# Hybrid encoder step on one core: one portion of the top-k search left out of two units, and the norms of the output stage cut in halves

## The chip, the cores and the metric

The kernel runs on 1 core of one Trainium2 chip. The metric is device microseconds (us) of one execution, start to end; several executions are timed and the median counts. Besides these, one execution was profiled, and all rows below come from it.

## The reference, cut to what matters

One step of an encoder with two layers over 1024 prompt frames (eight tiles of 128 rows) and eight requests of 16 frames (together one more tile, number 8, called `ST_`). Each layer does, in float32:

```python
p = split_proj(rmsnorm(x, g_norm[l]) @ w_in[l])
o_a = dsa_prompt(...)     # A: attention over the top-k keys that an indexer scores
o_b = fox_prompt(...)     # B: causal attention with decays
o_c = band_prompt(...)    # C: attention within a band, learned bias
o_m = mem_attend(...)     # M: attention into 256 memory tokens
x = x + merge(p, o_a, o_b, o_c, o_m, w_out[l])   # gates, concat, @ w_out
```

with rmsnorm(x, g) = x * rsqrt(mean(x*x) + eps) * g, and one last rmsnorm behind the second layer. Branch A needs, for every query row, the k-th largest of its indexer scores.

## The kernel before, in words

One function, `program_order` (from line 155), writes the whole program out as one list of steps; then every engine walks that list and issues its own part of each step, in that order. So the place of a step in the list sets its place in the queue of each engine.

**Units.** A layer projects the nine tiles through chunks of the weights: B1, B2 (queries and keys, values and gates of B), C1, C2, M1, A2, and at the end O0, O1 (the two halves of `w_out`). One chunk of one tile, as (C1, 6), is a unit: `project` (line 252) emits its TensorE matmuls in pieces (steps `Pp` and `P`) and slips other work between them. The attention of a tile or of a pair of requests is a pack, as (B,4,0,2) or, for requests, (B,s3,3,1); a branch has four packs of requests, s0 to s3. Packs go through a pipe of two: `advance` (193) emits scores on TensorE (`S`), reciprocals of sums (`Z`), the transposes of the probabilities (`T`) and, on VectorE, the logits (`L`, line 1884); `settle` (241) takes the oldest pack out and emits its product with the values (`V`; VectorE multiplies it by the gate, line 1916). Where the pack taken out is the last one of a branch's requests, `settle` also emits `R`: TensorE gathers the four packs into one tile in a PSUM buffer of `psT` (line 1360), and VectorE multiplies that by the gates (line 1922) and so frees the buffer. Step `GT` of the next unit transposes the result. `psT` has two buffers, taken in turn by `R`, by `T` (one or two each) and by `GT`.

**The search.** The k-th score is found bit by bit: 33 rounds, all on VectorE. Round i is a `bit` step (three small operations, lines 1798 to 1808, then a count over the three strips of `FIRST`, line 1607) and a `rest` step (counts over the four strips of `REST`); then `equals`, `ranks` and `mask` make the masks of each strip. `select(time)` (178) adds `time` to a budget and emits steps of the search while the budget is above zero, each taking its planned cost off it. `project` calls it twice for a unit (four times where a unit takes two packs), each time with that share of `pace`, which is all the planned cost over the number of units from (B1, 0) to (M1, 5). The steps of A may come only when the search is done (line 202).

**The output stage.** `multiply` (420) handles a pair of tiles p and one half of `w_out` as seven products `G` 0 to 6 of a fast matrix scheme: TensorE needs a `psX` buffer for each (two, in turn), and VectorE adds each product to one or two tiles of the residual (line 1716) and so frees the buffer. Finished tiles get their norm: step `norm`, called from `normalize` (407) after `G` 1 and `G` 3 or before a unit of tile 8. ScalarE sums the squares and takes the root (1411, 1413), VectorE takes the reciprocal (1645) and writes x * rstd * gain over 1024 columns in one operation (1650), whose end sets `normed`. Then the tile is transposed (`turn`) for the next layer, or, behind the last layer, SyncE stores it (`y`, line 1049) and loads another tile of the residual into its place (955). GpSimd forms some sums of rows meanwhile (`Sh` 2 and 3, line 2044). Norms at the start of layer 1 and of the memory tiles go another way, and the last norm of tile 8 has a path of its own (1625 to 1631).

Of the kernel before, what the change touches and what calls it, by code (L numbers as in the profile page):

```python
# [19 lines left out]
ALU = mybir.AluOpType  # L20
# [3 lines left out]
D = 1024  # L24
# [3 lines left out]
ST_ = NT  # L28
# [6 lines left out]
PAIRS = R // 2  # L35
# [65 lines left out]
def is_sample(pack):  # L101
    return isinstance(pack[1], str)
# [47 lines left out]
def program_order():  # L150
# [6 lines left out]
    pipe = [None, None]  # L157
# [13 lines left out]
    def emit(*s, ahead=0):  # L171
        o.append((layer[0] + ahead, s))
# [5 lines left out]
    def select(time):  # L178
        spare[0] += time
        while rounds and spare[0] > 0:  # L180
            x = rounds.pop(0)
            emit("K", x)
            spare[0] -= cost(x)
# [34 lines left out]
    def exponentials():  # L218

        while to_exp:  # L220
            emit("E", *to_exp.pop(0))
# [14 lines left out]
    def operands():  # L236
        turn_units()
        if gather:
            emit("GT", gather.pop())

    def settle():

        odd_heads()
        exponentials()
        old = pipe.pop()
        if pipe[1]:
            emit("V", pipe[1])
        if old and is_sample(old) and old[2] == PAIRS - 1:
            emit("R", old[0])
            gather.append(old[0])  # L250

    def project(c, t, two_packs=False):

        time = pace[0] / (4 if two_packs else 2)
        select(time)
        if two_packs:
            emit("Pp", c, t, 0, 1)
            operands()
            emit("Pp", c, t, 1, 3)
            odd_heads()  # L260
            select(time)
            add_sums(2)
            emit("Pp", c, t, 3, 4)
            settle()
            advance(queue.pop(0) if queue else None)
            select(time)
            emit("Pp", c, t, 4, 5)
            operands()
            emit("Pp", c, t, 5, 7)
        else:  # L270
            emit("Pp", c, t, 0, 2)
            operands()
            emit("Pp", c, t, 2, 5)
        odd_heads()
        select(time)
        add_sums(2)
        emit("P", c, t)
        if c == "A2":
            to_turn.append((c, t))
        elif c in ("C1", "M1") and t == ST_:  # L280
            emit("Q", (c[0], "s0", 0, 1))
# [25 lines left out]
    for l in range(DEPTH):  # L307
        layer[0] = l
        last = l == DEPTH - 1
# [92 lines left out]
                queue.append(("A", f"s{j}", j, 1))  # L402

        outs = [("O0", 0), ("O0", 1), ("O1", 0), ("O1", 1), ("O0", 2), ("O1", 2), ("O0", 3), ("O0", ST_), ("O1", 3), ("O1", ST_)]
        to_norm, normed = [], []

        def normalize():
            if to_norm:
                t = to_norm.pop(0)
                emit("norm", t, ahead=1)  # L410
                if last:
                    emit("y", t, ahead=1)
                else:
                    normed.append(t)

        def turn_normed():
            if normed:
# [2 lines left out]
        def multiply(c, p):  # L420

            for n in range(7):
                emit("G", c, p, n)
                add_sums(1)
                if n == 1:
                    operands()
                if n == 3:
                    odd_heads()
                if n in (1, 3):
                    normalize()  # L430
                if n >= 5:
                    turn_normed()
            if c == "O1" and p < 2:
                for i in range(4):
                    emit("Sh", p + 2, i)
# [195 lines left out]
def encoder(nc, d):  # L631
# [3 lines left out]
    with ExitStack() as ctx:  # L635
# [25 lines left out]
        gain = gate[:, 0:4, :].rearrange("p a b -> p (a b)")  # L661
# [27 lines left out]
        rstd = sb("rstd", 3, NORMS)  # L689
# [31 lines left out]
        for l, s in order:  # L721
            k = s[0]
# [45 lines left out]
        normed = Signal(sem("tile_normed"), norms)  # L768
# [140 lines left out]
        def normed_place(l, n):  # L909

            return work[:, 3, :] if 0 < l < DEPTH and n == ST_ else tile_of(l, n)[1]

        def tile_of(l, n):

            u = (l, ("m", n)) if n > ST_ else (l, ("x", n)) if l == 0 else (l - 1, ("r", n))
            return u, xt[xt_slot[u]]
# [651 lines left out]
        def _(dve):  # L1568
            v = nc.vector
# [41 lines left out]
            for l, s in order:  # L1611
                NOW[0] = l
                k = s[0]
# [4 lines left out]
                elif k == "half":  # L1618
                    n = s[1]
                    _, src = tile_of(l, n)  # L1620
# [3 lines left out]
                elif k == "norm" and (l, s[1]) == (DEPTH, ST_):  # L1624
                    n = s[1]
                    _, src = tile_of(l, n)
# [4 lines left out]
                                           in1=gain[:, 512:D], op0=ALU.mult, op1=ALU.mult).then_inc(normed.sem, 1)  # L1631
                elif k == "norm":
                    n = s[1]
# [10 lines left out]
                    u, src = tile_of(l, n)  # L1644
                    v.reciprocal(rstd[:, 2, n:n + 1], rstd[:, 1, n:n + 1])
                    dve.drain()
                    if u[1][0] == "r" and l < DEPTH and n != ST_:
                        dve.wait_ge(*x_saved[n].on("O0", l - 1))
                        dve.wait_ge(*x_saved[n].on("O1", l - 1))
                    v.scalar_tensor_tensor(out=normed_place(l, n), in0=src, scalar=rstd[:, 2, n:n + 1],  # L1650
                                           in1=gain, op0=ALU.mult, op1=ALU.mult).then_inc(normed.sem, 1)
                elif k == "turn":
                    n = s[1]
                    if comes_turned(l, n):
# [3 lines left out]
                    else:  # L1658
                        dve.wait_ge(*S.fill(s).on(s))
                        src = S.ap(s)[:, 4 * P:8 * P].rearrange("p (b c) -> p b c", b=4)  # L1660
                        v.tensor_copy(turned_tile(n, 4), src).then_inc(S.empty(s).sem, 1)
                    dve.drain().then_inc(h_dve.sem, 1)
                elif k == "P" and (l, s[1:]) in worked.upto:
                    c, t = s[1:]
# [42 lines left out]
                elif k == "G":  # L1707

                    c, p, n = s[1:]
# [12 lines left out]
                elif k == "P" and s[1][0] == "O":  # L1722

                    c, t = s[1:]
# [15 lines left out]
                elif k == "ip":  # L1740
                    _, t, h = s
# [74 lines left out]
                elif k == "K":  # L1816

                    t = s[1][1]
# [503 lines left out]
```

## Time and profile before

| | |
|---|---|
| runs | 1676.73, 1676.39, 1676.5 us; median 1676.5 us |
| the profiled execution's own time | 1673.46 us |
| its span (first to last instruction) | 1671.7 us |
| mean granted TensorE clock | 0.999 |
| instructions | 28349 |
| busy: TensorE, VectorE, ScalarE, GpSimd | 99%, 65%, 37%, 17% of the span |

Between span and time lie 1.8 us that no instruction fills. Of the rows, "[2.12 <-DVE gate L1922]" at the end of one means that the engine sat idle for 2.12 us before it, until VectorE's operation of line 1922 on `gate` was done. PE is TensorE, DVE VectorE, ACT ScalarE, POOL GpSimd, SP SyncE. An operation's duration can overlap the next one's start a little, so steps from start to start are used where sums matter.

### The profile page before, as it was taken

The page shows a single profiled execution, that of the slowest core. Times are in us where ns is not written, and L with a number is a line of the kernel's source. Part 1 is how long each engine was busy: PE and PEld are TensorE (multiplying, and loading weights), DVE is VectorE, ACT ScalarE, POOL GpSimd, SP SyncE. Part 2 cuts the span into 40 slices and gives each one's busy share as a digit, 9 for nine tenths or more (in the row PEclk, how much of TensorE's full clock was granted, in tenths as well). Part 3 has the DMA queues.
Part 4 walks back from the last instruction along what each step waited for, and adds up shares of the span by engine and source line. Part 5 has one row for each costly group of instructions (what it writes and reads, how often), then busy time and mean ns, then how long its engine had stood idle before and what let it go on. Part 6 is the DMA issues. An engine that isn't in the chain of part 4 may idle for free.

```text
span 1671.7 us, 28349 instructions
## 1 busy us (share of the span) xinstructions
PE 1646.8 (99%) x9815; PEld 1113.6 (67%) x9815; DVE 1092.6 (65%) x2849; ACT 624.0 (37%) x1509; POOL 280.9 (17%) x476
## 2 busy tenths in 40 slices
PE   9999999999999999999999999999999999999998
PEld 4466666766668755688754766666666787556885
DVE  4747888788878433655445288887888783347454
ACT  3632333423344445432134323343333434554311
POOL 1233322100010020023021423220000010201210
PEclk9999999999999999999999999999999999999999
DMA  9443324122132341202251523341233133412031
GB/s 339 159 172 101 130 96 144 40 78 94 64 134 96 95 128 53 82 28 89 102 179 50 172 79 130 93 145 42 79 111 104 73 111 103 123 35 83 1 101 63
DMA packets 46381, 171.32 MB, mean 102 GB/s; under 512 B 11472, under 2 KB 11952, under 8 KB 43040
## 3 DMA queue, kind: packets, MB, share of 16 engines
q1 hardware_dynamic: 29632, 130.68, 23.1%
q0 software_dynamic: 16608, 38.83, 7.1%
q8 instruction: 80, 1.31, 0.3%
q14 instruction: 61, 0.50, 0.1%
HBM read 141.83 MB, written 30.73 MB: 103 GB/s over the span
## 4 chain that ended last, share of the span: by engine, by line
PE 73%; DVE 20%; issue 3%; ACT 1%; DVEq 1%; POOL 1%; ACTq 1%
PE psX L1148 39%; DVE lower L1607 13%; PE psX L1177 10%; PE psT L1061 7%; PE psX L1351 6%; PE psS L1284 5%; DVE work L1884 3%; PE psS L1204 2%; PE psX L1061 1%; ACT gate L1411 1%; DVE gate L1687 1%; PE psX L1326 0%; PE psS L1260 0%; PE psS L1061 0%; PE psS L1253 0%
## 5 line engine op out<-in xcount | busy, mean ns | idle before, releaser
L1148 PE MATMUL psX<-wring,hT 128*128 128x512 f32 (+2 forms) x1504 | 604.5, 545 | 0.0
L1607 DVE TENSOR_SCALAR_CACHE_REDUCE lower<-sc,thr 128x640 uint8<-128x640 f32 (+5 forms) x462 | 407.2, 933 | 17.4 <-issue 9.4
L1148 PEld LDWEIGHTS psX<-wring,hT 128*128 128x128 f32 x1504 | 271.4, 190 | 217.7 <-issue 210.0
L1148 PE MATMUL psX<-hT,wring 128*128 128x256 f32 (+1 forms) x1600 | 327.8, 359 | 0.0
L1548 ACT COPY work<-psT 128x512 f32<-128x512 f32 (+2 forms) x352 | 157.1, 487 | 411.4 <-PE psT L1061 411.1
L1148 PEld LDWEIGHTS psX<-hT,wring 128*128 128x128 f32 x1600 | 274.1, 190 | 31.1 <-issue 2.0
L1539 ACT ACTIVATE work<-work,stat 128x256 f32<-128x256 f32 (+7 forms) x288 | 199.4, 693 | 119.6 <-DVEq L1887 103.3
L1061 PEld LDWEIGHTS psT<-con,work 128*128 128x128 f32 x1080 | 121.8, 141 | 73.7 <-issue 53.5
L1061 PE MATMUL psT<-con,work 128*128 128x128 f32 x1080 | 159.1, 279 | 9.0 <-DVE gate L1922 9.0
L1884 DVE CUSTOM_DVE_ANT_0 work<-psS,bias 128x640 f32<-128x640 f32 (+7 forms) x120 | 86.2, 718 | 37.2 <-issue 22.9
L1932 POOL DMA_DIRECT2D scratch_oscr<-gate x54 | 30.6, 567 | 356.9 <-DVEq L1918 304.9
L1284 PE MATMUL psS<-kv,qT 64*128 64x512 f32 (+3 forms) x384 | 69.9, 482 | 1.5 <-DVE stat L1884 1.5
L1884 DVE CUSTOM_DVE_ANT_0 work<-psS,sc 128x384 f32<-128x384 f32 (+5 forms) x48 | 42.8, 891 | 39.8 <-PE psT L1061 34.9
L1351 PE MATMUL psX<-work,kv 128*64 128x128 f32 x1056 | 68.2, 277 | 0.0
L1351 PEld LDWEIGHTS psX<-work,kv 128*64 128x64 f32 x1056 | 56.7, 137 | 12.8 <-issue 12.3
L1177 PE MATMUL psX<-wring,hT 128*128 128x256 f32 x256 | 58.1, 380 | 0.0
L1716 DVE TENSOR_TENSOR kv<-psX,kv 128x256 f32<-128x256 f32 (+1 forms) x70 | 37.0, 535 | 29.6 <-PE psX L1177 28.7
L1716 DVE TENSOR_TENSOR xr<-psX,xr 128x256 f32<-128x256 f32 (+1 forms) x70 | 36.9, 535 | 28.0 <-PE psX L1177 27.0
L1530 ACT ACTIVATE work<-psS 128x640 f32<-128x640 f32 (+5 forms) x52 | 39.1, 752 | 42.4 <-PE psS L1204 25.8
L1539 ACT ACTIVATION_READ_ACCUMULATOR work<-work,stat 128x1 f32 x288 | 53.7, 187 | 0.0
L1916 DVE TENSOR_TENSOR gate<-psX,gate 128x256 f32<-128x256 f32 (+1 forms) x64 | 22.9, 358 | 46.1 <-ACTq L1556 39.4
L1284 PEld LDWEIGHTS psS<-kv,qT 64*128 64x128 f32 x384 | 32.7, 186 | 30.4 <-issue 24.7
(283 smaller groups left out, 1902.6 us busy)
## 6 DMA issues: line engine op xcount, KB each, us to landing
wring<-in_w SPq DMA_DIRECT2D x16, 2048.0 KB, 8.5
cache<-in_kB SPq DMA_DIRECT2D x16, 512.0 KB, 5.7
cache<-in_vB SPq DMA_DIRECT2D x16, 512.0 KB, 4.8
cache<-in_kC SPq DMA_DIRECT2D x16, 512.0 KB, 6.7
cache<-in_vC SPq DMA_DIRECT2D x16, 512.0 KB, 4.8
scratch_oscr<-gate POOLq DMA_DIRECT2D x54, 128.0 KB, 2.0
hT<-scratch_oscr SPq DMA_DIRECT2D x18, 384.0 KB, 3.0
kv<-in_x SPq DMA_DIRECT2D x9, 512.0 KB, 5.5
```

Of the source, the lines that this page charges most:

```text
L1061: return pe.transpose(out, src, ident)
L1148: mm = pe.matmul(out, lhs, rhs, start=(kt == 0), stop=(kt == KT - 1))
L1177: mm = pe.matmul(X.ap(s)[:, 0:W], lhs[:, kt, :], rhs[:, kt, :], start=(kt == 0), stop=(kt == KT // 2 - 1))
L1204: mm = pe.matmul(S.ap(u)[:, c0:c1], qT[half, h // 2, t * P:(t + 1) * P], kA[half, 0, c0:c1], start=True, stop=True)
L1284: mm = pe.matmul(S.ap((s, hp))[:, at + c0:at + c1], q[half, :], keys[half, k0 + c0:k0 + c1], start=True, stop=True)
L1351: mm = pe.matmul(o[64 * hp:64 * hp + 64, i // 2 * P:(i // 2 + 1) * P], v, turned_buf(hp)[:, at:at + P], start=(b == 0), stop=(b == len(kb) ...
L1530: nc.scalar.activation(index_buf(l, s)[:, 0:L], S.ap(s)[:, 0:L], ACT.Relu).then_inc(S.empty(s).sem, 1)
L1539: nc.scalar.activation(x, x, ACT.Exp, scale=-1.0, bias=stats(p)[:, 0, i:i + 1], accum_out=stats(p)[:, 1, i:i + 1]).then_inc(probs.sem, 1)
L1548: nc.scalar.copy(turned_buf(hp)[:, 512 * g:512 * g + w], T.ap(u)[:, 0:w]).then_inc(T.empty(u).sem, 1)
L1607: v.tensor_scalar(lower[:, at:at + STRIP_L[t]], sc[:, o], thr[:, n:n + 1], 0.0, ALU.is_lt, ALU.add, accum_out=below[:, n:n + 1])
L1716: last = v.tensor_tensor(x, X.ap(s)[:, 0:W].unsqueeze(1).to_broadcast([P, c1 - c0, W]), x, ALU.add)
L1884: last = v.tensor_tensor_reduce(dst, src, b_, -1.0, -NEG, ALU.add, ALU.min, nm)
```

## The change

The second portion of the search is left out of a unit whose `settle` will emit `R`. The budget isn't raised there either, so every later step of the search moves. In the output stage a norm becomes two steps: `norm` takes the reciprocal and the first 512 columns, `norm2` the other 512, followed by a drain that sets `normed`; in `multiply`, `norm` stands after `G` 1 or 3 and `norm2` after `G` 2 or 4. Elsewhere the two stand together.

```diff
+    def gathers_next():
+
+        old = pipe[-1]
+        return old and is_sample(old) and old[2] == PAIRS - 1
+
     def settle():
 
         odd_heads()
         exponentials()
+        gathers = gathers_next()
         old = pipe.pop()
         if pipe[1]:
             emit("V", pipe[1])
-        if old and is_sample(old) and old[2] == PAIRS - 1:
+        if gathers:
             emit("R", old[0])
             gather.append(old[0])
@@ project
         odd_heads()
-        select(time)
+        if not gathers_next():
+            select(time)
         add_sums(2)
         emit("P", c, t)
@@ output stage
-        to_norm, normed = [], []
-
-        def normalize():
+        to_norm, half_done, normed = [], [], []
+
+        def begin_norm():
             if to_norm:
-                t = to_norm.pop(0)
-                emit("norm", t, ahead=1)
+                half_done.append(to_norm.pop(0))
+                emit("norm", half_done[0], ahead=1)
+
+        def end_norm():
+            if half_done:
+                t = half_done.pop()
+                if not (last and t == ST_):
+                    emit("norm2", t, ahead=1)
                 if last:
                     emit("y", t, ahead=1)
                 else:
                     normed.append(t)
+
+        def normalize():
+            begin_norm()
+            end_norm()
@@ multiply
                 if n in (1, 3):
-                    normalize()
+                    begin_norm()
+                if n in (2, 4):
+                    end_norm()
@@ VectorE
-                    v.scalar_tensor_tensor(out=normed_place(l, n), in0=src, scalar=rstd[:, 2, n:n + 1],
-                                           in1=gain, op0=ALU.mult, op1=ALU.mult).then_inc(normed.sem, 1)
+                    v.scalar_tensor_tensor(out=normed_place(l, n)[:, 0:512], in0=src[:, 0:512], scalar=rstd[:, 2, n:n + 1],
+                                           in1=gain[:, 0:512], op0=ALU.mult, op1=ALU.mult)
+                elif k == "norm2":
+                    n = s[1]
+                    _, src = tile_of(l, n)
+                    v.scalar_tensor_tensor(out=normed_place(l, n)[:, 512:D], in0=src[:, 512:D], scalar=rstd[:, 2, n:n + 1],
+                                           in1=gain[:, 512:D], op0=ALU.mult, op1=ALU.mult)
+                    dve.drain().then_inc(normed.sem, 1)
```

## Rows read from the trace of the kernel before

**Rows 1.** The page, part 1: busy time, share of span, instructions.

```profile
PE 1646.8 (99%) x9815; PEld 1113.6 (67%) x9815; DVE 1092.6 (65%) x2849; ACT 624.0 (37%) x1509; POOL 280.9 (17%) x476
```

**Rows 2.** Waits of TensorE, whole span: engine line <- releaser: us, times, longest.

```profile
PE psT L1061 <- DVE gate L1922: 9.0, 4, 2.5
PE psX L1177 <- DVE kv L1716: 2.2, 2, 1.1
PE psX L1177 <- DVE xr L1716: 2.1, 4, 1.0
```

**Rows 3.** Timeline of TensorE near the gathering of B, layer 1: start, length, what.

```profile
249.51 0.64 PE L1360 MATMUL psT<-om,con 128*32 128x128 f32 x16
...
251.57 0.66 PE L1061 MATMUL psT<-con,work 128*128 128x128 f32 x4
254.35 0.33 PE L1061 MATMUL psT<-con,work 128*128 128x128 f32 x1 [2.12 <-DVE gate L1922]
```

**Rows 4.** Timeline of VectorE there: `rest` of round 11, then `V` and `R`.

```profile
249.79 0.88 DVE L1607 TENSOR_SCALAR_CACHE_REDUCE lower<-sc,thr 128x640 uint8<-128x640 f32 x1 [0.15 <-issue]
...
253.10 0.29 DVE L1916 TENSOR_TENSOR gate<-psX,gate 128x128 f32<-128x128 f32 x1
253.87 0.42 DVE L1922 TENSOR_TENSOR gate<-psT,gate 128x256 f32<-128x256 f32 x1 [0.49 <-issue]
```

**Rows 5.** The same for C, layer 1, both engines.

```profile
449.80 0.33 PE L1061 MATMUL psT<-con,work 128*128 128x128 f32 x1 [2.54 <-DVE gate L1922]
...
444.97 0.17 DVE L1798 TENSOR_TENSOR over<-below,con 128x7 int32<-128x7 f32 x1
...
448.00 0.74 DVE L1607 TENSOR_SCALAR_CACHE_REDUCE lower<-sc,thr 128x512 uint8<-128x512 f32 x1
```

**Rows 6.** Busy by stretch (units M1, layer 1), and VectorE's first long idle time there.

```profile
500.00:560.00 60.00, 60.00 (x437) 48.31 (x436) 43.88 (x102) 24.84 (x67) 4.94 (x10) 1.00 0.25 89
...
554.48 0.42 DVE L1916 TENSOR_TENSOR gate<-psX,gate 128x256 f32<-128x256 f32 x1 [2.89 <-ACTq L1556]
```

**Rows 7.** Timeline of TensorE in the output stages: the products that waited, and two that didn't.

```profile
767.53 1.99 PE L1177 MATMUL psX<-wring,om 128*128 128x256 f32 x8 [0.34 <-DVE xr L1716]
...
779.88 1.97 PE L1177 MATMUL psX<-qT,mK 128*128 128x256 f32 x8 [0.38 <-DVE xr L1716]
...
1597.64 1.99 PE L1177 MATMUL psX<-wring,om 128*128 128x256 f32 x8 [1.15 <-DVE kv L1716]
...
1609.76 1.97 PE L1177 MATMUL psX<-qT,mK 128*128 128x256 f32 x8 [1.01 <-DVE kv L1716]
1611.56 1.89 PE L1177 MATMUL psX<-cache,hT 128*128 128x256 f32 x8
1613.29 1.89 PE L1177 MATMUL psX<-wring,bias 128*128 128x256 f32 x8
...
1634.47 1.97 PE L1177 MATMUL psX<-qT,sc 128*128 128x256 f32 x8 [0.31 <-DVE xr L1716]
```

**Rows 8.** Norms on VectorE: one line's durations (ns min/median/max), then its timeline, and GpSimd's.

```profile
L1650 DVE SCALAR_TENSOR_TENSOR xr<-xr,rstd,gate x7: 1284/1284/2322, 760.3 to 1662.6; 128x1024 f32<-128x1024 f32 x7
...
777.78 1.62 DVE L1650 SCALAR_TENSOR_TENSOR kv<-kv,rstd,gate 128x1024 f32<-128x1024 f32 x1
...
1606.95 2.32 DVE L1650 SCALAR_TENSOR_TENSOR xr<-xr,rstd,gate 128x1024 f32<-128x1024 f32 x1
...
1667.86 0.75 DVE L1630 SCALAR_TENSOR_TENSOR kv<-kv,rstd,gate 128x512 f32<-128x512 f32 x1
...
778.50 2.04 POOL L2044 TENSOR_TENSOR om<-hT,lower 128x512 f32<-128x512 f32 x1 [0.18 <-issue]
...
1606.93 1.26 POOL L2044 TENSOR_TENSOR om<-hT,lower 128x512 f32<-128x512 f32 x1 [0.18 <-issue]
```

**Rows 9.** SyncE's load behind the first store of `y`, and VectorE's first use of it.

```profile
1594.41 0.32 SPq L955 DMA_DIRECT2D kv<-scratch_xres  x1
...
1605.94 0.68 DVE L1716 TENSOR_TENSOR kv<-psX,kv 128x512 f32<-128x512 f32 x1
```

## The prediction, made blind

> **What bounds the kernel.** Read the page's busy shares first: TensorE is busy for 99% of the span, 1646.8 of 1671.7 us [rows 1]. Nothing that only relieves VectorE can pay unless TensorE was waiting for it, and all idle time of TensorE together is 24.9 us. So the second view is the list of TensorE's waits, for the part of those 24.9 us that the change can reach: four waits of 9.0 us in all for line 1922, the step `R`, and six of 4.3 us for the additions of the output stage [rows 2]. The third view is the timeline around each of these ten.
>
> **Gathering units.** In layer 1, branch B, TensorE has transposed the first 512 columns of a pack by 252.23 (251.57 + 0.66) and the last transpose starts at 254.35, 2.12 us late: it needs the `psT` buffer that `R` filled, and VectorE empties it only at 254.29 [rows 3, 4]. VectorE wasn't waiting for data. TensorE had finished the gathering product at 250.15, but VectorE was in the second portion of the search, from 249.79 on, and took `V` at 253.10 and `R` after it [rows 3, 4]. That portion is what the change removes from this unit; it holds VectorE for 3.3 us. Without it `V` can follow at about 249.9, and `R` is bounded by the gathering product, 250.15, plus hand-over: done by 250.6 to 251.1. TensorE asks for the buffer at 252.23, so at least 1.1 us stay to spare and the whole wait goes. In branch C the portion is `bit` of round 29, 444.97 to 448.74, 3.8 us; TensorE asked for the buffer at 449.80 - 2.54 = 447.26, and `R` ends near 446 without the portion [rows 5]. Layer 2 repeats both: the row counts four waits, none above 2.5 us [rows 2]. Branches M and A gather too, but the search has no step left when they do, and no wait of theirs is in the list. **Term 1: -9.0 us** [rows 2]; its bounds are -9.0 and, should another hand-over to TensorE take over half of it, -4.5.
>
> **What is moved.** The budget isn't raised in the left-out call, so nothing is dropped: 33 rounds and seven masks remain, and each step of the search from `rest` 11 on is issued one portion later, from round 28 on two portions later. Going through the planner's sum (7.13 units of budget for a unit, 3.78 for a `bit`, 3.53 for a `rest`): (B1,7) gets `rest` 11 and `bit` 12 instead of `bit` 12 and `rest` 12, and so on to (C1,1); there the old order had an empty portion, which the new order uses and has in (C2,0) and (C2,1) instead; (C1,6) keeps `bit` 28 and loses its second; and the last mask moves from the third portion of (M1,4) to the third of (M1,5), far ahead of the first pack of A. Whether VectorE is later for TensorE than it was is a matter of two sums: up to (M1,4) it has 3.3 to 3.8 us less behind it (about 7 after the second gathering), while TensorE is ahead by 2.1 us, then by 4.7 (2.12 + 2.54). The first is always the larger, so no logits come later relative to TensorE. Only in (M1,5) are the sums even, and there VectorE stands 4.7 us worse. The cover is its idle time: 16.1 us of the 60 us that hold (M1,0) to (M1,5), with a single hole of 2.9 us in the very unit that now gets `ranks` and `mask` of strip 7 [rows 6]. **Term 2: 0**, bounds 0 and +1; if that cover were gone, the price would be the whole 4.7 us a layer. GpSimd and SyncE take no part in the search but for the stored mask of tile 8, wanted only by A.
>
> **Norms.** A norm of 1024 columns holds VectorE for 1.28 us [rows 8], while TensorE needs a buffer emptied every 1.73 us (from product to product where none waits [rows 7]), so an addition behind it can be late. Each wait [rows 7], read with its cause:
> - 1597.64, 1.15 us: the norm before it waited for ScalarE's root, and only its own 1.28 us can be shortened. Half of 1024 columns takes 0.75 us by the one row of that size [rows 8], or 0.6 by halving, so the addition is 0.6 us earlier: -0.6. The same place in layer 1 waited 0.34, all of which goes.
> - 1609.76, 1.01 us: here the norm took 2.32 us, 1.04 more than elsewhere, beside a sum of GpSimd that began at 1606.93 and lasted 1.26 [rows 8]. The first half would still be held by that 1.04, so again only the cut half comes off, -0.6, and it leaves 0.4.
> - 779.88, 0.38 us: the norm took 1.62 and GpSimd's next sum, begun at 778.50, took 2.04 instead of 1.26 [rows 8]: each held the other up. With two halves the first ends near 778.8, GpSimd's sum then runs to 780.1, and the second half, due at 779.2, is held to 780.1 and ends at 780.7. The two additions of `G` 3 (0.42 and 0.68) then end at 781.8, where TensorE, ready for `G` 4 at 779.5, wants the buffer at 779.5 + 1.73 = 781.2. So 0.38 goes and 0.55 comes: +0.2.
> - 1634.47, 0.31 us, and its like in layer 1, some 0.2 us: nothing beside them, both go.
>
> Sum -0.6 - 0.34 - 0.6 + 0.2 - 0.31 - 0.2 = **term 3: -1.9 us**, out of 4.3 plus 0.2. Bounds: -4.5 if all waits go, +1.2 if each of the twelve norms inside `multiply` costs TensorE one hand-over of 0.1. Should the second halves never meet GpSimd, the third item is -0.4 and the term -2.4.
>
> The Trainium skill ("SBUF — State Buffer", Who interferes with whom) says that VectorE and GpSimd share a pair of ports as an exclusive lock: a VectorE operation with two inputs in SBUF and a GpSimd operation that reads SBUF block each other for a whole instruction. By that rule the 2.32 and 2.04 us are one engine standing for the other, and the trace agrees. It speaks against this edit, since one norm asks for the ports once and two halves ask twice: the term is -1.9 by it and -2.4 if halving were all.
>
> Added: 17 more operations and 17 drains, 0.15 us or so each beyond halving (two of 0.75 against 1.28), near 4 us of VectorE beside TensorE's products: nothing but the above. Behind each second half queue the additions of the next product, costed above, and the `turn` or `y` that waits for `normed`, now up to a halved norm plus an addition later, about 0.5 to 1 us. The first load behind such a store is issued at 1594.41 and its tile used only at 1605.94, 11.5 us later [rows 9], so a delay of 1 us is covered. GpSimd's queue sees no norm. At the very end the last 1024-wide norm starts at 1662.6 and is over 3.9 us before tile 8's own last half starts at 1667.86 [rows 8]: nothing.
>
> **Sum.** -9.0 + 0 - 1.9 = -10.9 us on the profiled execution's 1673.46. The median of the runs is 1676.5, 3.0 us more; I carry the difference over unchanged: **1665.6 us**, 0.65% less. About 0.2% (3.4 us) is what a measurement of this kernel can tell from no change.
>
> **Rivals.**
> 1. *The norms don't pay.* Shared port and added hand-overs eat term 3, which lands between 0 and +0.5: -9.0 to -8.5, some 1667.7. For it: the two stretched operations. Against: three of the waits have no GpSimd work near. Chance 0.17.
> 2. *Another wait takes over at the gathering.* The late transposes also depend on ScalarE's copies out of `psT`; should half of each wait return there: -4.5 - 1.9 = -6.4, 1670.1. Against: ScalarE is 37% busy [rows 1]. Chance 0.06.
> 3. *Slower: the search comes due in M1.* Each layer owes two portions, 3.3 + 3.8 = 7 us, at the end of C. If VectorE can't take them beside its M logits, TensorE stands for logits in (M1,2) to (M1,5): up to 2 x 7 = 14.0 us against the 10.9 won, 1679.6. It decides the sign once over 5.5 us a layer reach TensorE. For it: VectorE is 73% busy there with back-to-back stretches. Against: its 16.1 us of idle time, and the debt is paid in an order of the same sort as before. Chance 0.03.
> 4. *The guard doesn't act where the wait is.* If the pipe's last entry at that call weren't the pack that `settle` takes, the portions would stay and term 3 alone be left: 1674.6, no change. Reading the list, the entry is the same one. Chance 0.03.
>
> The forecast has 0.71. The range takes in 1 and 2 nearly whole: low 1662.8 (terms -9.0 and -4.5, with 0.2 for rounding), high 1670.6 (rival 2 with 0.5 on top).
> Faster by over 0.2%: 0.94; within: 0.03; slower: 0.03.
>
> **What would show it.** In TensorE's waits the row of line 1922 is gone and no row above 1 us takes its place; the busy total stays 1646.8 and the span falls by the idle time. VectorE's `R` ends about 1 us before TensorE's transpose. `rest` 11 follows in (B1,7). VectorE's hole of 2.9 us near 554 is filled. Near 780 a 512-wide norm is longer than 0.8 us beside GpSimd. A new row "PE psT <- ACT work L1539" with several us would prove rival 3 right, one for ScalarE's copies rival 2.

## The result, and the profile after

The changed kernel takes 1660.07 us, the median of four executions (1659.41 to 1660.91), against 1676.45 us before, measured beside it: a ratio of 0.9903, 95% interval [0.9886, 0.992], 16.4 us less. The sign and the two places were as forecast, but the gain is half as large again as the 10.9 us of the sum, and the time lies 2.7 us below the low end of the range. The profiled execution itself fell by 14.05 us, from 1673.46 to 1659.41 us. So two differences want a cause: 3.15 us between the sum and the two profiled executions, and 2.35 us between these and the medians.

The page of the changed kernel, its span and part 1 [rows 1 before]:

```profile
span 1657.6 us, 28383 instructions
...
PE 1644.7 (99%) x9815; PEld 1114.8 (67%) x9815; DVE 1099.6 (66%) x2866; ACT 623.4 (38%) x1509; POOL 281.1 (17%) x476
```

TensorE's idle time fell from 24.9 to 12.9 us, 12.0 us, and its busy time by 2.1 us with the same 9815 products. The list of its waits, whole span (us in total, times, longest), against [rows 2]:

```profile
PE psS L1223 <- ACT work L1549: 1.9, 5, 0.6
PE psX L1076 <- DVE credit L1592: 1.7, 1, 1.7
PE psX L1196 <- DVE xr L1741: 1.2, 2, 1.0
PE psX L1196 <- DVE kv L1741: 1.1, 2, 0.6
PE psS L1303 <- DVE stat L1909: 0.5, 1, 0.5
PE psX L1196 <- POOLq L2070: 0.3, 1, 0.3
PE psT L1080 <- DVEq L1764: 0.2, 1, 0.2
```

The 9.0 us for `R` are gone and nothing came in their place. The additions of the output stage (L1716 before, L1741 now) fell from 4.3 to 2.3 us, beside a new wait of 0.3 us (L2070). One row fell that the prediction never looked at. The list of before had it as

```profile
PE psS L1284 <- DVE stat L1884: 1.5, 4, 0.5
```

and 0.5 us of it is left (L1303 now): score products that waited for VectorE's logits.

**Where the steps are.** Both traces hold the same 9815 products of TensorE in the same order. I numbered them, subtracted the start of each in the new trace from its start in the old, and noted where the difference steps up (a wait went) or down (one came), from its level before a place to its level behind it. In us of the trace before:

| where | steps | sum |
|---|---|---|
| the four gatherings (254.35, 449.80, 1083.04, 1278.19) | 2.35, 2.76, 2.06, 2.77 | 9.94 |
| two score products (433.96, 1262.36) | 0.58, 0.29 | 0.87 |
| output stage of layer 1 (767.53, 779.88, 781.69, 806.09) | 0.55, 0.62, -0.50, 0.28 | 0.95 |
| output stage of layer 2 (1597.64, 1609.76, 1611.56, 1634.47) | 0.54, 0.53, -0.26, 0.54 | 1.35 |
| 1515.91 | 0.26 | 0.26 |
| first products of the program, at 7 us | 0.52 | 0.52 |
| a third score product (1067.70), and 1540.15 | 0.23, -0.11 | 0.12 |

That is 14.01 of the 14.03 us. The same matching of the experiments below says which part of the change a step belongs to. Those at 433.96 and 1262.36 come with the left-out portions (0.58 and 0.29 in experiment 1, nothing in 2), those at 806.09 and 1515.91 with the halved norms (0.28 and 0.26 in experiment 2, nothing in 1). The step at 1067.70 belongs to neither: experiment 2 has 0.19 of it without the left-out portions, and the second profile of the kernel before (experiment 4) has 0.2 of it without any change. The last two lines are chance, as the first products of any two executions differ by as much.

**The gathering of B, layer 1.** TensorE's timeline in the changed kernel, against [rows 3]:

```profile
248.93 0.64 PE L1379 MATMUL psT<-om,con 128*32 128x128 f32 x16
249.50 1.56 PE L1303 MATMUL psS<-kv,qT 64*128 64x512 f32 x8
250.99 0.77 PE L1080 MATMUL psT<-con,work 128*128 128x128 f32 x5
```

and VectorE's, against [rows 4]:

```profile
250.34 0.29 DVE L1941 TENSOR_TENSOR gate<-psX,gate 128x128 f32<-128x128 f32 x1 [1.27 <-ACTq L1575]
250.77 0.42 DVE L1947 TENSOR_TENSOR gate<-psT,gate 128x256 f32<-128x256 f32 x1
...
253.29 0.88 DVE L1626 TENSOR_SCALAR_CACHE_REDUCE lower<-sc,thr 128x640 uint8<-128x640 f32 x1 [0.15 <-issue]
```

The five transposes now run as one group: 0.77 us where four and one took 0.66 + 0.33 = 0.99. The 0.22 us are booked as busy though they belong to the wait, which is why each gathering gave 0.2 us more than its idle row. It is 0.9 of the 2.1 us by which the busy total fell; 0.5 more are the first products, and the rest is in similar pieces at other steps. `rest` 11 stands in the next unit. But see how near it was. `R` ends at 250.77 + 0.42 = 251.19, and TensorE asks at 250.99 + 0.77 - 0.27 = 251.49 (0.27 is the length of the last transpose). The margin is 0.3 us, not 1.1 or more: VectorE no longer searches, yet `V` starts only at 250.34, after 1.27 us of standing for ScalarE, which the old order had hidden behind the search.

**Output stage, layer 1.** VectorE, then GpSimd, then TensorE in the changed kernel, near the place of 779.88 before:

```profile
770.96 0.75 DVE L1669 SCALAR_TENSOR_TENSOR kv<-kv,rstd,gate 128x512 f32<-128x512 f32 x1
771.62 0.42 DVE L1741 TENSOR_TENSOR xr<-psX,xr 128x256 f32<-128x256 f32 x1
772.13 1.25 DVE L1674 SCALAR_TENSOR_TENSOR kv<-kv,rstd,gate 128x512 f32<-128x512 f32 x1
...
771.19 1.65 POOL L2069 TENSOR_TENSOR hT<-hT 128x512 f32<-128x512 f32 x1 [0.18 <-issue]
773.01 1.51 POOL L2069 TENSOR_TENSOR om<-hT,lower 128x512 f32<-128x512 f32 x1 [0.18 <-issue]
...
774.66 1.97 PE L1196 MATMUL psX<-cache,hT 128*128 128x256 f32 x8 [0.26 <-POOLq L2070]
```

A half takes 0.75 us alone and 1.25 beside GpSimd, whose sums take 1.65 and 1.51 instead of 1.26, and TensorE gets a new wait of 0.26 us. It is the product behind the one of 779.88 (781.69 in the trace before), where the prediction's third item had put it, at 0.55 us. The rows show how a meeting goes: the operation that comes second stands until the first is done. The second half, begun at 772.13, ends at 773.38, 0.54 us behind the end of the sum that began at 771.19. That holds for the norm of 1.62 us in the kernel before as well. The item set it beside the sum of 778.50, but the norm began at 777.78, inside the sum ahead of that one, which ended at 778.33:

```profile
777.06 1.27 POOL L2044 TENSOR_TENSOR hT<-hT 128x512 f32<-128x512 f32 x1 [0.18 <-issue]
```

### The profile page after: what moved, and what is told of

Its sections match the earlier page's. It is cut to its first block, busy times and chain, and to the rows that moved or that the text cites. A ratio compares the mean times of both kernels' runs of the same rounds, so it can differ in the third digit from the quotient of the medians.

```text
span 1657.6 us, 28383 instructions
## 1 busy us (share of the span) xinstructions
PE 1644.7 (99%) x9815; PEld 1114.8 (67%) x9815; DVE 1099.6 (66%) x2866; ACT 623.4 (38%) x1509; POOL 281.1 (17%) x476
## 4 chain that ended last, share of the span: by engine, by line
PE 90%; DVE 6%; ACT 1%; issue 1%; POOL 1%; ACTq 0%; DVEq 0%; POOLq 0%
PE psX L1167 50%; PE psX L1196 10%; PE psT L1080 8%; PE psS L1303 7%; PE psX L1370 7%; DVE lower L1626 3%; PE psS L1223 2%; PE psX L1345 1%; PE psX L1080 1%; PE psS L1279 1%; DVE work L1909 1%; ACT gate L1430 1%; PE psS L1080 0%; PE psS L1272 0%; PE psS L1243 0%
## 5 line engine op out<-in xcount | busy, mean ns | idle before, releaser
L1167 PEld LDWEIGHTS psX<-wring,hT 128*128 128x128 f32 x1504 | 271.9, 191 | 217.0 <-issue 209.5
L1303 PE MATMUL psS<-kv,qT 64*128 64x512 f32 (+3 forms) x384 | 69.9, 483 | 0.5 <-DVE stat L1909 0.5
L1741 DVE TENSOR_TENSOR kv<-psX,kv 128x256 f32<-128x256 f32 (+1 forms) x70 | 36.9, 535 | 27.8 <-PE psX L1196 26.3
L1741 DVE TENSOR_TENSOR xr<-psX,xr 128x256 f32<-128x256 f32 (+1 forms) x70 | 36.9, 535 | 26.0 <-PE psX L1196 24.9
L1196 PEld LDWEIGHTS psX<-wring,hT 128*128 128x128 f32 x256 | 47.9, 190 | 7.2 <-issue 1.3
L1303 PEld LDWEIGHTS psS<-kv,qT 64*128 64x128 f32 x384 | 32.6, 186 | 29.4 <-issue 24.7
```

Source lines behind the costliest of these rows:

```text
L1167: mm = pe.matmul(out, lhs, rhs, start=(kt == 0), stop=(kt == KT - 1))
L1196: mm = pe.matmul(X.ap(s)[:, 0:W], lhs[:, kt, :], rhs[:, kt, :], start=(kt == 0), stop=(kt == KT // 2 - 1))
L1303: mm = pe.matmul(S.ap((s, hp))[:, at + c0:at + c1], q[half, :], keys[half, k0 + c0:k0 + c1], start=True, stop=True)
L1741: last = v.tensor_tensor(x, X.ap(s)[:, 0:W].unsqueeze(1).to_broadcast([P, c1 - c0, W]), x, ALU.add)
```

## The experiments

**1. The left-out portion alone** (e1_skip). The norms go back to one operation of 1024 columns:

```diff
-                if n in (1, 3):
-                    begin_norm()
-                if n in (2, 4):
-                    end_norm()
+                if n in (1, 3):
+                    normalize()
```

> The skipped portions alone, norms as before. Matched product by product, the two traces put 9.75 us of TensorE's gain at the four late transposes and 1.3 us at four score products that waited for VectorE's logits or sat just behind one. Theory (the gain is made where the trace shows it): the span falls by 11.0 to 11.6 us against the span of before, the wait of TensorE for the R step is gone, and no score product waits more than 0.6 us. Rival (the timed executions gain more than the traces show, and at the gatherings): the timed median falls by 13.5 us or more while the span falls by 11.3.

Measured: 1661.58 us (four executions, 1661.22 to 1663.03) against 1676.47, ratio 0.9917 [0.9904, 0.9931]: 14.9 us less. Its profiled execution has a span of 1659.5 us, 12.2 less than the first profile of the kernel before, of which the first products give 1.1 by chance; the other 11.1 lie at the low end of the 11.0 to 11.6 of the theory. The median fell by over 13.5 us, so the rival holds: the timed executions gain some 3 us that the two traces don't show. Either the first profile was not a fair picture of the kernel before, or the gain has a part outside the trace. Experiment 4 tells.

**2. The halved norms alone** (e2_norms):

```diff
-        if not gathers_next():
-            select(time)
+        select(time)
```

> The norms in halves alone, every portion of the search in its old place. Theory: steps of 0.6, 0.6, -0.35, 0.1 in layer 1 and 0.5, 0.5, -0.2, 0.4 in layer 2, so the span falls by 2.1 us; the four waits of 9.0 us for R are back. Rival (the halves work only because the skip has changed the alignment to GpSimd): under 1 us. Rival (timed executions gain more than traces show, in the output stage): the median falls by 4 us or more.

Measured: 1674.44 us (eleven executions, 1672.88 to 1678.63), ratio 0.9995 [0.9986, 1.0005]. The medians differ by 2.0 us, as term 3 wants, but the interval holds no change too, so the timing by itself is inconclusive. The trace is not: against the kernel before, the steps of the output stage are 0.54, 0.09, -0.76, 0.28 in layer 1 and 0.54, 0.52, -0.26, 0.54 in layer 2, 1.5 us in all, and 0.26 more at 1515.91. The meeting with GpSimd costs 0.76 here (a wait of 0.52 us) and 0.50 in the changed kernel. The span of this execution, 1672.6 us, is 0.9 us longer all the same, where 2.1 us less was expected: a fall of TensorE's clock behind one wait took 1.7 us (experiment 4 explains it), and two score products at 63 and 68 us came 1.3 us later. TensorE's waits have the four of `R` back:

```profile
PE psT L1079 <- DVE gate L1946: 9.0, 4, 2.5
```

**3. Leave the portion out, but let the next call take both** (e3_budget; norms of one operation as in 1). It tells whether it is enough that the gathering is free, or whether the search must stay behind:

```diff
-        if not gathers_next():
+        if gathers_next():
+            spare[0] += time
+        else:
             select(time)
```

> As the skip alone, but the skipped unit's share is added to the budget, so the next unit's first portion brings both owed steps at once and every later step of the search stands where it stood before. Theory (1.3 us of the gain come from having the rest of the search one portion later): the four late transposes still gain 9.0 to 9.75 us, the gain of the score products goes, span 9 to 10 us under before. Rival (the double portion of 7 us makes the logits behind it late): TensorE waits 1 us or more for logits or probabilities right behind each gathering, and the gain is below 7 us. Rival (deferring doesn't matter): 11.3 us as with the skip.

Measured: 1667.06 us (1666.46 to 1667.3), ratio 0.9948 [0.9935, 0.996], 5.5 us slower than experiment 1. The gatherings keep their gain (2.35, 2.76, 2.06, 2.77 us). Between the profiled executions of 3 and 1 lie 5.7 us, of which 3.9 are new waits for logits, 0.9 the gain at 433.96 and 1262.36 that is lost again, and 1.2 chance at the first products, with 0.4 the other way in the output stage. TensorE's waits show the price, the same kind of row that the changed kernel has at 0.5:

```profile
PE psS L1293 <- DVE stat L1893: 4.7, 8, 0.9
```

and its timeline shows where, at the score products of the unit right behind a gathering:

```profile
260.15 1.31 PE L1360 MATMUL psX<-work,kv 128*64 128x128 f32 x20
262.30 1.56 PE L1293 MATMUL psS<-kv,qT 64*128 64x512 f32 x8 [0.85 <-DVE stat L1893]
```

Two portions in one call make the logits late. So the order in which the deferred steps come back is worth nearly half as much as the gatherings; that the budget isn't raised is a part of the change and not a detail of it.

**4. The kernel before, unchanged, profiled again** (e0_before), since experiment 1 put its first profile in doubt.

> The kernel before, unchanged, to see how its profiled execution stands to its timed ones. Theory (the 3.0 us between the profiled execution's 1673.5 and the median 1676.5 is chance of one execution): this profiled execution lies within 1.5 us of the median of the timed ones. Rival (a profiled execution of this kernel is always faster than an unprofiled one): again 2.5 to 3.5 us below the median.

Measured: 1676.99 us (ten executions, 1674.82 to 1679.27), ratio 1.0004 [0.9995, 1.0013], and a profiled execution of 1679.27 us with a span of 1677.5. Between span and time lie 1.8 us, as in every execution of every kernel here but those of experiment 6 (2.1 us): there is no fixed excess of 3.0 us outside the span. This profiled execution lies 2.3 us above the median, the first lay 3.0 below, so a profiled one isn't always fast, and the theory's 1.5 us was too narrow. Its timeline of TensorE at the gathering of B, layer 1, shows what made it slower:

```profile
254.81 0.33 PE L1061 MATMUL psT<-con,work 128*128 128x128 f32 x1 [2.13 <-DVE gate L1922]
254.98 3.24 PE L1148 MATMUL psX<-hT,wring 128*128 128x256 f32 x8
258.01 0.63 PE L1061 MATMUL psT<-con,gate 128*128 128x128 f32 x2
```

In the first profile the same eight products took

```profile
254.52 1.90 PE L1148 MATMUL psX<-hT,wring 128*128 128x256 f32 x8
```

The windows of the slow execution (busy by engine, then the granted clock, DMA share, GB/s) name the cause:

```profile
253.00:255.00 2.00, 0.19 (x2) 0.19 (x3) 1.24 (x5) 0.31 (x1) 0.00 (x0) 1.00 0.02 4
255.00:257.00 2.00, 2.00 (x7) 1.65 (x7) 1.47 (x5) 0.27 (x1) 0.00 (x0) 0.59 0.00 0
257.00:259.00 2.00, 2.00 (x7) 1.56 (x7) 1.75 (x6) 0.32 (x1) 0.00 (x0) 0.55 0.00 0
259.00:262.00 3.00, 3.00 (x18) 2.64 (x18) 1.62 (x4) 0.21 (x2) 0.55 (x1) 1.00 0.12 44
```

Behind the idle stretch the granted clock falls to half, from 2.4 to 1.2 GHz, for some 3 us: products start 0.43 us apart instead of 0.214, and by the matching of products each such stretch loses 1.68 us. In this execution that follows three of the four waits for `R`; in the first profile it followed none. The three make 5.0 of the 5.8 us between the two profiles, and a score product that waited 1.3 us for ScalarE instead of 0.6 makes 0.8. The first profile was the cheap end of the scatter.

**5. Half of the search work back in front of `R`** (e6_half): the changed kernel with an extra count over two strips, whose result nothing uses. It leaves a wait at the gatherings, but a short one.

```diff
                 elif k == "R":
+                    if s[1] in "BC":
+                        count_below(REST[:2])
```

> The changed kernel, with two counts (1.75 us of VectorE) put between V and R in the gathering units of B and C, results unused. From the trace of the changed kernel VectorE empties the buffer 0.3 us (B) and 0.85 us (C) before TensorE asks, so TensorE should idle 1.3 to 1.5 us in B and 0.8 to 0.9 in C, 4.4 us in the four units together. Theory (only TensorE's longer idle stretches, 2 us as before the change, are at times followed by a stretch at the lower clock): the median rises by 4 to 5 us over the changed kernel's 1660, to 1664.5, the spread stays under 2 us, and the granted clock stays at 0.999. Rival (any idle stretch costs clock): 1667 or more, with a spread of several us. Rival (VectorE is the bound): more than 7 us, waits of TensorE elsewhere.

Measured: 1666.56 us (1666.25 to 1668.1), ratio 0.9937 [0.9925, 0.995]. TensorE's waits:

```profile
PE psT L1080 <- DVE gate L1949: 4.7, 4, 1.4
```

The extra count puts `R` 1.75 us later behind `V` (2.18 us from start to start instead of 0.43), and TensorE stands 1.34 us at the first gathering: 0.4 us of it were free. That is the margin of 0.3 us from the other side. Its clock stays at 1.00 behind all four, and the spread is 1.9 us. But the median rose by 6.5 us, not by 4 to 5, and came near the 1667 of the rival. The matching of products against the changed kernel shows that the clock has no part in it: the four places cost 5.5 us, the idle rows of 4.7 and 0.2 apiece, and the rest is in the output stage, 1.0 us of it at the meeting with GpSimd near 776.

**6. A whole count there** (e4_one): `count_below(REST)` in the same place.

> The same with all four counts of REST (3.2 us), so that TensorE should idle 2.7 us in B and 2.2 in C, 9.8 us in all, nearly as long as in the kernel before, but with the search still deferred. Theory: the waits cost 9.8 us, and on top some of the four are followed by 3 us at half clock that lose 1.4 us each, so single executions lie between 1670 and 1676, median 1672 to 1673.5, spread 3 us or more, granted clock 0.996 to 0.999. Rival (the scatter of the kernel before comes from elsewhere): 1669.5 to 1670.5 with a spread under 2 us.

Measured: 1674.61 us (eleven executions, 1672.4 to 1675.29), ratio 0.9984 [0.9975, 0.9993]. The wait is about that of the kernel before, 0.7 us more in all:

```profile
PE psT L1080 <- DVE gate L1949: 9.7, 4, 2.7
```

The matching of products puts 10.5 us on the gatherings and 1.7 us on one fall of the clock, behind the third. A load of weights that came 1.3 us late, with a step of 1.6, belongs to this profiled execution too, and I have no cause for it. The rival of no scatter (1669.5 to 1670.5) is out, but the median is 1.1 us above the theory's range, and the clock doesn't order these eleven: one at 0.999 took 1675.11 us, one at 0.998 took 1673.02.

**7. Two whole counts there** (e5_two): `count_below(REST)` twice, with a drain between them.

> The same with the four counts twice (6.4 us): idle stretches of 5.9 and 5.4 us, 22.6 us in all. Theory: the longer TensorE idles the surer the clock falls, so all four are followed by a stretch at half clock, 1.4 us or more lost at each; median 1660 + 22.6 + 5.6 to 8 = 1688 to 1691, granted clock 0.996 or less in every execution, and the spread is smaller than with one extra count, since every execution pays. Rival (no clock effect): 1682 to 1683.5. Rival (the clock loss grows with the idle time): 1693 or more.

Measured: 1693.29 us (1692.21 to 1694.05), ratio 1.0094 [1.008, 1.0109], clock 0.991 to 0.993. The timeline of TensorE:

```profile
257.70 0.48 PE L1080 MATMUL psT<-con,work 128*128 128x128 f32 x1 [6.28 <-DVE gate L1951]
257.97 3.62 PE L1167 MATMUL psX<-hT,wring 128*128 128x256 f32 x8
```

and its windows:

```profile
255.00:257.00 2.00, 0.00 (x0) 0.00 (x0) 2.00 (x7) 0.00 (x0) 0.00 (x0) 0.53 0.00 0
257.00:259.00 2.00, 1.30 (x4) 1.12 (x5) 1.48 (x6) 0.27 (x1) 0.00 (x0) 0.50 0.00 0
259.00:262.00 3.00, 3.00 (x10) 2.35 (x9) 2.85 (x7) 0.00 (x0) 0.00 (x0) 0.51 0.00 0
```

Here all four stretches have half clock behind them, at a loss of 2.1 to 2.9 us each. Between the profiled executions of this kernel and the changed one lie 34.1 us; the four waits of 23.0 us, their 0.2 us more apiece and some 10 us of half clock make 33.8 of them. The median lies above the theory's 1691, where the second rival had it: the loss grows with the idle time, from the 1.68 us behind 2 us to these 2.1 to 2.9.

One profiled execution of each kernel gives this picture:

| kernel | idle time at the four gatherings | half clock behind |
|---|---|---|
| before, first profile | 2.12, 2.54, 1.84, 2.54 | none |
| before, second profile (4) | 2.13, 2.53, 1.84, 2.54 | first, second, fourth |
| halved norms alone (2) | 2.13, 2.54, 1.77, 2.54 | third |
| a whole count (6) | 2.68, 2.14, 2.69, 2.15 | third |
| half a count (5) | 1.34, 1.16, 1.35, 0.81 | none |
| two counts (7) | 6.28, 5.39, 5.93, 5.39 | all |
| the change | none | none |

Idle stretches of 1.8 to 2.7 us were followed by half clock in 5 of 16 places, and the length doesn't decide between them: 1.77 us fell and 2.69 us fell, 2.54 and 2.68 did not. The timed executions say the same without a trace. Of 54 executions of the kernel before, those of experiment 4 among them, the four with a mean clock of 0.999 took 1673.6 us on average and the eight with 0.996 took 1678.4; three falls of 1.68 us would be 5.0. Most of the 54, thirty, have 0.997. Since the first profile has 0.999 with no fall and the second 0.996 with three, that is about two falls, 3.4 us by this estimate, near the 3.0 between the first profile and the median. The changed kernel, and the one of experiment 5, lie within 2 us from lowest to highest, at 0.999 or 1.0. Not all scatter is the clock, though: the four executions of experiment 8, below, span 3.9 us at 0.999 or 1.0.

**8. Each half of a norm one product later** (e7_later). The changed kernel still waits in the output stage, so this moves the halves:

```diff
-                if n in (1, 3):
-                    begin_norm()
                 if n in (2, 4):
+                    begin_norm()
+                if n in (3, 5):
                     end_norm()
```

> The changed kernel with each norm of the output stage one product later: first halves after products 2 and 4, second halves after 3 and 5. Theory: the three waits left there (0.61 us before the last product of the pair whose norm waits for ScalarE's root, 0.48 and 0.26 beside GpSimd's sums) go, TensorE's waits in the output stages fall from 2.6 to under 1 us, and the span falls by 1.2 us: 1658.9, near the edge of what can be told. Rival (second half and two additions of product 3 together are longer than a product, 1.85 against 1.73 us): new waits of 0.1 to 0.3 us in every pair, gain under 0.5 us. Rival (stores and turns come too late): slower by 0.5 us or more.

Measured: 1657.02 us (1655.75 to 1659.6), ratio 0.9881 [0.9865, 0.9896], 1.9 us below the 1658.9 expected. The theory sized only the three waits; matched against the changed kernel the trace gains 2.6 us (0.50, 0.87 and 0.98 at those places, and 0.2 at the first products). TensorE's waits there didn't fall under 1 us, since one of 1.0 us remains. It is no wait for a norm: in the kernel before it is this row, with VectorE at the logits of line 1884 ahead of the addition, and the prediction counted it in its 4.3 us without an item for it.

```profile
1545.09 1.97 PE L1177 MATMUL psX<-wring,bias 128*128 128x256 f32 x8 [1.04 <-DVE xr L1716]
```

Both kernels were then timed side by side.

**9. The changed kernel again** (e8_after), unaltered.

> The changed kernel again, unaltered, next to the kernel with the halves one product later, on one chip and in one call. If the clock explains the excess over my sum, its executions again lie within 2 us of each other near 1660 with a granted clock of 0.998 or more, while those of the kernel before scatter from 1673 to 1680 with 0.995 to 0.999. If instead the first call met a chance, the median moves by 1 us or more from 1660.1.

Measured: 1660.23 us (five executions, 1660.06 to 1660.66), clock 0.999 to 1.0, while the kernel before scattered from 1673.85 to 1678.16 beside it (ratio 0.9906 [0.9892, 0.992]). The first result stands.

**10. The later halves again** (e9_later).

> Halves of the norms one product later, timed a second time. By the matching of products it spares TensorE 2.3 us of waits in the output stage of both layers: median 1657.8, within 0.5, and below the changed kernel in every pair of executions. The rival, that 1657.0 was chance and the place of the halves makes no difference: a median within 1 us of the changed kernel's in this call.

Measured: 1657.66 us (four executions, 1656.99 to 1658.09), all below the lowest of the changed kernel, ratio to before 0.9891 [0.9877, 0.9905]. So it is 2.6 us faster than the change by the two medians, 2.1 by the matching of the two traces. TensorE's waits have lost the row for `kv`:

```profile
PE psX L1196 <- DVE xr L1741: 1.7, 3, 1.0
PE psS L1303 <- DVE stat L1909: 0.5, 1, 0.5
```

VectorE's timeline in layer 2 (the new order), where the changed kernel waited 0.61 us at 1584.40:

```profile
1582.67 0.42 DVE L1741 TENSOR_TENSOR xr<-psX,xr 128x256 f32<-128x256 f32 x1 [0.73 <-PE psX L1196]
1583.01 0.41 DVE L1741 TENSOR_TENSOR kv<-psX,kv 128x256 f32<-128x256 f32 x1
1583.51 0.16 DVE L1664 RECIPROCAL rstd<-rstd 128x1 f32<-128x1 f32 x1
1583.75 0.75 DVE L1669 SCALAR_TENSOR_TENSOR xr<-xr,rstd,gate 128x512 f32<-128x512 f32 x1
```

In the changed kernel the reciprocal stood ahead of these two additions and made VectorE idle until ScalarE had the root:

```profile
1582.69 0.16 DVE L1664 RECIPROCAL rstd<-rstd 128x1 f32<-128x1 f32 x1 [1.86 <-ACT rstd L1432]
1582.93 0.75 DVE L1669 SCALAR_TENSOR_TENSOR xr<-xr,rstd,gate 128x512 f32<-128x512 f32 x1
1583.60 0.41 DVE L1741 TENSOR_TENSOR xr<-psX,xr 128x256 f32<-128x256 f32 x1
```

One product later the root is there when it is asked for, and the waits go that halving had only shortened. The meeting with GpSimd stays a matter of phase. In experiment 8 the half comes first, at 771.57, and takes its own 0.75 us, while GpSimd's sum takes 1.65; TensorE doesn't wait. In experiment 10 the half stands for the sum, and TensorE waits 0.33 us:

```profile
772.15 1.84 DVE L1669 SCALAR_TENSOR_TENSOR kv<-kv,rstd,gate 128x512 f32<-128x512 f32 x1
...
775.07 1.97 PE L1196 MATMUL psX<-cache,hT 128*128 128x256 f32 x8 [0.33 <-DVE xr L1741]
```

## Why the prediction was wrong

**The step that failed.** "The median of the runs is 1676.5, 3.0 us more; I carry the difference over unchanged". Those 3.0 us were not something outside the kernel that stays whatever one changes. They were for the most part half clock behind the very waits that the change takes away, which by chance were absent from the one profiled execution. With the waits gone the median lies 0.7 us above the profiled execution in the changed kernel's first runs, 0.3 in experiment 1 and nothing in experiment 9, where the kernel before has 3.0. Put back at a length of 0.8 to 1.4 us (5), they bring neither a fall nor scatter; lengthened (7), they bring half clock every time. The right carry was 0.7: 1673.46 - 10.9 + 0.7 = 1663.3. This accounts for the 2.35 us between profiles and medians, the largest single part of the miss. The other 3.15 lie in the terms below: with them right and the carry wrong the forecast would have been 1662.5, so neither error alone accounts for the miss. The granted clock of the other executions and a second profile would have shown it; the first profile, at 1.00 behind all four waits, could not.

The Trainium skill ("TensorE: Matmul & The Clock Gate", HAM oscillation — how this bites in real kernels) tells of this mechanism: idle stretches between bursts of products put TensorE's clock back to half, and the products behind them pay, so that a wait costs more than its row. Its example has longer waits than the four here. The traces agree at 5.4 us or more (4 of 4); that 1.8 to 2.7 us can be enough too, in 5 of 16 places, is what these traces show and the page does not say. The prediction didn't weigh it.

**Term 1, -9.0, was mis-sized: -9.9 us.** The mechanism was right in its main points: the portion in VectorE's way, the late `psT` buffer, all four waits gone. What was missing is the 0.2 us by which a wait exceeds its idle row. "At least 1.1 us stay to spare" was wrong: 0.3 us by the rows of after, 0.4 by experiment 5. I had taken VectorE to be ready as soon as the search left, and overlooked that `V` would then stand for ScalarE, 1.27 us here. Rival 2 stayed away, but a late ScalarE, by this other path, was 0.3 us from bringing a wait back.

**Term 2, 0, was mis-sized: -0.9 us.** "So no logits come later relative to TensorE" was right, but they came earlier, and two score products had been waiting for them. The row of 1.5 us stood in the same list as [rows 2], and I didn't ask what a lighter VectorE would do to it. Experiment 3 shows that these 0.9 us hang on the deferring: with the steps given back at once they are gone, and the same change is 5.5 us slower. Rival 3 stayed away. VectorE's hole of 2.89 us near 554 [rows 6] is filled, with 45.9 us busy in 500 to 560 where it had 43.9, the next hole there being 2.21 us at 559.92, and no row for late logits of M has grown.

**Term 3, -1.9, nearly held: -2.3 us by the steps** (0.95 + 1.35), -2.0 by the medians of experiment 2, whose interval is too wide to prove it; 0.26 us more at 1515.91 stood in no item. Item by item it was less exact. The item at 1597.64 (-0.6) gave 0.54, that at 1609.76 (-0.6) gave 0.53 and gave 0.26 back at the next product. The collision with GpSimd (+0.2) came out as 0.62 won and 0.50 lost. The two waits with nothing beside them (-0.31 and -0.2) gave 0.54 and 0.28. The longer half at 1593.71 took 1.79 us beside GpSimd, where 0.75 is its own. Rival 1 is out for this kernel: the norms pay in layer 1 too, though by experiment 2 only just (0.54 + 0.09 - 0.76 + 0.28 = 0.15). What the meeting costs differs from one execution to the next: the second profile of the changed kernel (experiment 9) waits 0.52 us there where the first waits 0.26.

**Rival 4** is out, since the guard acts in all four places. "The busy total stays 1646.8" was wrong by 2.1 us, 0.9 of it for the reason given at term 1.

In sum, of 5.5 us missed: 0.9 in the gatherings, 0.9 in the score products, 0.7 in the norms with the step at 1515.91, 0.6 of chance, and 2.35 in the carried difference, which the runs explain by the clock, although how often the clock falls can't be forecast from them.

## What to carry to other kernels

Before a sum is made against one profiled execution, look at the clock and time of the others: a kernel with scattering times and a granted clock below that of the profile may pay more for its waits than their rows say, and that part can go with the waits. When an engine is relieved at one place, read the whole list of waits for that engine, since every small row for it may move, and ask what it will stand for next: here it was 0.3 us from a new wait. Work taken away from a tight spot should flow back slowly (at once cost 5.5 us here), and an operation that needs another engine's result belongs behind whatever can run without it.

## What the runs showed of the hardware

- TensorE's clock can fall to half behind an idle stretch of only 1.77 us, in a kernel that keeps it busy 99% of the span, and costs 1.7 us more each time; the same place at the same length falls in one execution and not in the next.
- With 5.4 to 6.3 us of idle time it fell every time, already during the stretch (0.53 in the window before TensorE started again), and cost 2.1 to 2.9 us.
- A norm half of VectorE that met a sum of GpSimd stood until the sum was done and ended 0.54 us behind it (772.13 in the changed kernel: 1.25 us instead of 0.75); where the half came first, the sum took 1.65 us instead of 1.27.
- A wait that cuts a group of pipelined transposes in two costs 0.22 us beyond its idle row, which the profile books as busy time.
